# A transformer layer on one core: modulation, first norm and input projection in one block, with the large loads first

### What does this kernel compute?

```python
def _layer(x, cond, lp, w_router, b_router, ctx):
    mod = (jax.nn.silu(cond) @ lp['w_ada'] + lp['b_ada'])[:, None, :]
    sh1, sc1, g1, sh2, sc2, g2 = jnp.split(mod, 6, axis=-1)
    h = _rms_norm(x, lp['norm1']) * (1 + sc1) + sh1
    mix, new_ctx = _mixers(h, lp, ctx)          # begins with h @ lp['w_in']; attention adds the table rpb
    x = x + g1 * mix
    h = _rms_norm(x, lp['norm2']) * (1 + sc2) + sh2
    x = x + g2 * _moe(h, w_router, b_router, lp['w_gate'], lp['w_up'], lp['w_down'])
    return x, new_ctx
```

### What was edited?

The three stages become one, `stage_front`, so two barriers between them go. The weights of modulation are issued first, then the first weight group, the x tiles, the second group and most of the constants; the small vectors go through ScalarE's queue, four of them as rows that one transpose turns. Modulation's products go to four groups of 32 output partitions, and a product with a selecting matrix `pick` sums these and turns them. Squares move from ScalarE to VectorE. TensorE's program turns tile t + 1 and then multiplies unit t. The copy of the bias table is issued after the last weight group, and attention waits for it.

```diff
-STAGES = [stage_modulation, stage_norm1, stage_project, stage_heads, stage_attention,
+STAGES = [stage_front, stage_heads, stage_attention,
...
         def _(sp):
+            for n in range(NB):
+                sp.dma_start(s.ada_ring[n], w_ada[:, :, n * 512:(n + 1) * 512]).then_inc(ada_in[n], 16)
+            load_projection(sp, s, d, 0)
+            for t in range(NT):
+                src = d["x_prompt"][0] if t == 0 else d["x_sample"][0, (t - 1) * P:t * P, :]
+                sp.dma_start(s.x_all[:, t, :], src).then_inc(s.x_in[t], 16)
+            load_projection(sp, s, d, 1)
+            sp.dma_start(s.cst[:, FIRST_CST:CST_W], d["consts"][:, FIRST_CST:CST_W]).then_inc(consts_in, 16)
+            sp.wait_ge(turned, NT)
+            for g in range(2, len(GROUPS)):
                 if FREE_AFTER[g] is not None:
                     sp.wait_ge(product, last_of[FREE_AFTER[g]] + 1)
                 load_projection(sp, s, d, g)
+            sp.dma_start(d["rpb_rows"].rearrange("r (n w) -> r n w", w=RPB_W),
+                         d["rpb"][0].rearrange("h r w -> (h r) w").unsqueeze(1).to_broadcast([NA_H * 15, RPB_REP, RPB_W])).then_inc(s.rpb_stored, 16)
...
         def _(pool):
+            for t in range(NT):
+                pool.wait_ge(n_high, t + 1)
+                nc.gpsimd.tensor_tensor(tile_of_third(s.hT_low, t), tile_of_third(s.hT_whole, t),
+                                        tile_of_third(s.hT_high, t).bitcast(F32), ALU.subtract).then_inc(n_low, 1)
...
         def _(act):
+            split(0)
+            deviate(0)
+            deviate(1)
+            for t in range(NT):
+                if t + 2 < NT:
+                    deviate(t + 2)
+                if t == 0:
+                    act.wait_ge(mod_done, 3)
+                act.wait_ge(turned, t + 1)
...
+                    nc.scalar.activation(tile_of_third(s.hT_whole, t)[:, k], ps, ACT.Identity, bias=s.mod_b1[:, k, c:c + 1],
+                                         scale=s.mod_a1[:, k, c:c + 1]).then_inc(n_act, 1)
...
+                nc.scalar.copy(tile_of_third(s.hT_high, t), tile_of_third(s.hT_whole, t)).then_inc(n_high, 1)
+                if t == 6:
+                    split(1)
+                if t >= 2 and t % 2 == 0:
+                    evict(t - 2)
...
         def _(dve):
+            def square(t):
+                dve.wait_ge(s.x_in[t], 16)
...
+                nc.vector.scalar_tensor_tensor(s.junk1, s.x_all[:, t, :], 1.0, s.x_all[:, t, :], ALU.mult, ALU.mult,
+                                               accum_out=s.ss[:, t:t + 1]).then_inc(squared, 1)
...
+            square(0)
+            square(1)
+            split(0)
+            scale_rows(0)
+            dve.wait_ge(mod_done, 3)
+            for t in range(NT):
+                if t + 2 < NT:
+                    square(t + 2)
+                if t + 1 < NT:
+                    scale_rows(t + 1)
+                dve.wait_ge(turned, t + 1)
...
+                if t == 7:
+                    split(1)
+                if t >= 3 and t % 2 == 1:
+                    evict(t - 2)
...
         def _(pe):
+            def mod_rows(n):
+                pe.wait_ge(ada_in[n], 16)
+                if n >= 2:
+                    pe.wait_ge(partial_out, n - 1)
+                for k in range(KD):
+                    j = k % 4
+                    mm = nc.tensor.matmul(s.bank[n % 2][32 * j:32 * (j + 1), :], s.silu_wide[:, k, :], s.ada_ring[n][:, k, :],
+                                          start=(k < 4), stop=(k >= 4))
+                mm.then_inc(rows_done, 1)
...
+            for n in range(NB):
+                mod_rows(n)
+                if n >= 1:
+                    mod_turn(n - 1)
+            mod_turn(NB - 1)
+            turn(0)
+            for t in range(NT):
+                if t + 1 < NT:
+                    turn(t + 1)
...
+                unit(t)
+            for i in range(NT, len(units)):
+                unit(i)
```

More of the change, by code:

```diff
@@ L66 @@
 _at = 0
-for _name, _n in (("ident", P), ("tri_f", P), ("tri_b", P), ("block", P), ("ident64", HEAD), ("tri64", 3 * HEAD),
+for _name, _n in (("ident", P), ("pick", 2), ("tri_f", P), ("tri_b", P), ("block", P), ("ident64", HEAD), ("tri64", 3 * HEAD),
                   ("cap", 3 * HEAD), ("floor", 3 * HEAD), ("level", 6 * 3 * HEAD), ("colmask", GRID), ("before", P), ("ones", P),
@@ L72 @@
 CST_W = _at
+FIRST_CST = P + 2
 THIRD = N_TOK // 3
@@ L141, in views @@
     cst = lambda name, *shape: view(CST[name][0], *(shape or (CST[name][1],)))
+    s.pick = cst("pick")
     s.ident, s.tri_f, s.tri_b, s.block = cst("ident"), cst("tri_f"), cst("tri_b"), cst("block")
@@ L159, in views @@
     s.silu = view(at, KD, 2); at += 16
-    s.cond = view(at, KD, 2); at += 16
+    s.bias1 = view(at, 2 * KD); at += 16
     assert at <= 3072, at
     B = 3072
-    s.mod = view(B, 2 * D)
     s.ada_ring = [view(B + 2 * D + i * 4096, KD, 512) for i in range(ADA_EARLY)]
-    s.b_ada = view(30820, 2 * D)
+    s.mod_part = [view(35428 + 512 * i, 512) for i in range(2)]
+    s.vector_rows = view(36452, P)
+    s.silu_wide = view(36580, KD, 32)
+    s.junk1 = view(42232, D)
     s.hT_high = [parts(f"hT_high{i}", B + 3072 * i, KD, THIRD) for i in range(3)]
@@ L184, in views @@
     s.x_all = view(21604, NT, D)
-    s.xn_ring = [view(30820 + 1024 * i, D) for i in range(3)]
-    s.junk = view(33892, D)
     s.zero_rows = view(11776, D // 2)
@@ L299, in views, with stage_front @@
     s.big_a = view(37876, NT * DN_W)
-def stage_modulation(nc, s, d):
+def stage_front(nc, s, d):
     sem = s.sem
-    loaded, exp_done = sem("small_loaded"), sem("cond_exp_done")
+    ident_in, rows_in, consts_in, small_in = sem("ident_in"), sem("vector_rows_in"), sem("consts_in"), sem("small_in")
     ada_in = [sem(f"ada_in{i}") for i in range(ADA_EARLY)]
[L308 to L384, removed]
@@ L387, in stage_norm1 @@
[L387 to L430, removed]
-                nc.vector.tensor_scalar(s.xn_ring[t % 3], s.x_all[:, t, :], s.rstd[:, t:t + 1], None,
-                                        ALU.mult).then_inc(xn_ready, 1)
-            scale_rows(0)
-            scale_rows(1)
-            for t in range(NT):
-                if t + 2 < NT:
-                    scale_rows(t + 2)
-                dve.wait_ge(turned, t + 1)
-                c = 0 if t == 0 else 1
-                for k in range(KD // 2, KD):
-                    ps = place(t)[k // 4][:, (k % 4) * P:(k % 4 + 1) * P]
-                    nc.vector.tensor_scalar(tile_of_third(s.hT_whole, t)[:, k], ps, s.mod_a1[:, k, c:c + 1],
-                                            s.mod_b1[:, k, c:c + 1], ALU.mult, ALU.add).then_inc(dve_out, 1)
-        @block.tensor
-        def _(pe):
-            for t in range(NT):
-                pe.wait_ge(xn_ready, t + 1)
-                if t >= 2:
-                    pe.wait_ge(act_out, 4 * (t - 1))
-                    pe.wait_ge(dve_out, 4 * (t - 1))
-                for k in range(KD):
-                    tr = nc.tensor.transpose(place(t)[k // 4][:, (k % 4) * P:(k % 4 + 1) * P],
-                                             s.xn_ring[t % 3][:, k * P:(k + 1) * P], s.ident)
-                tr.then_inc(turned, 1)
@@ L459, in stage_project @@
-def stage_project(nc, s, d):
-    sem = s.sem
+    wide_set, vectors_turned, silu_done, vectors_out = sem("wide_set"), sem("vectors_turned"), sem("silu_done"), sem("vectors_out")
+    rows_done, partial_out, mod_turned, mod_chain, mod_done = [sem("mod_" + n) for n in ("rows_done", "partial_out", "turned", "chain", "done")]
+    eps_set, squared, std_done, rstd_done = sem("eps_set"), sem("n1_squared"), sem("n1_std"), sem("n1_rstd")
+    xn_ready, turned, n_act, n_dve, n_high, n_low = [sem("n1_" + n) for n in ("ready", "turned", "act_out", "dve_out", "high", "low")]
@@ L465, in stage_project @@
     taps_in, conv_chain, conv_done, conv_silu = sem("taps_in"), sem("conv_chain"), sem("conv_done"), sem("conv_silu")
+    w_ada = d["w_ada"][0].rearrange("(k p) n -> p k n", p=P)
+    NB = ADA_EARLY
+    NV = 3 * KD + 2 * KD
     NJ = CONV_ROW - 3
@@ L501, in out_of, with place @@
         return s.bank[i % 4][:, 0:(n if wc else GROUPS[g][1])]
+    def place(t):
+        return [s.bank[4 + 2 * (t % 2)], s.bank[5 + 2 * (t % 2)]]
+    vectors = s.bank[3][:, 0:NV]
     with nc.Block() as block:
@@ L505, in _ @@
         def _(sp):
-            with nc.allow_non_contiguous_dma(reason="conv taps onto partitions"):
-                for k in range(4):
-                    sp.dma_start(s.taps[:, :, k], d["dn_conv_w"][0, k].rearrange("(c p) -> p c", p=P)).then_inc(taps_in, 16)
-            for g in range(1, len(GROUPS)):
+            for n in range(NB):
[8 more added lines that the diff above has]
+            for g in range(2, len(GROUPS)):
                 if FREE_AFTER[g] is not None:
@@ L517, in _ @@
             sp.wait_ge(v_stored, 16)
+            sp.wait_ge(consts_in, 16)
         @block.gpsimd
         def _(pool):
+            pool.wait_ge(mod_turned, NB)
```

(136 more changed lines are left out.)

### What did one profiled run look like?

How to read it: one execution, slowest core, us unless ns; L and a number is a source line. 1 busy time by engine, 2 the same in 40 slices (tenths; PEclk the granted TensorE clock), 3 DMA queues, 4 the chain that set the end, 5 groups by cost and what they waited for, 6 DMA issues and landing times. The chain is left out here.

```text
span 1861.9 us, 34189 instructions
## 1 busy us (share of the span) xinstructions
PE 1554.6 (83%) x15034; PEld 1296.5 (70%) x15034; DVE 830.9 (45%) x1335; ACT 595.7 (32%) x898; POOL 235.6 (13%) x229
## 2 busy tenths in 40 slices
PE   6379999965999897999879994399999999999950
PEld 1279999964777644888744551398899889988940
DVE  0421244134666423555424344345564556455525
ACT  2321111134555601222121010345444535354511
POOL 0220000004110003664100002200000000000012
PEclk9679999976999989999989996699999999999975
DMA  9721011016410230000052118266666666666536
GB/s 315 42 69 45 1 46 46 29 24 153 117 21 2 92 138 30 7 3 4 3 196 56 46 68 260 47 226 233 215 231 226 225 218 236 226 217 225 193 114 237
DMA packets 134938, 227.18 MB, mean 122 GB/s; under 512 B 49762, under 2 KB 61026, under 8 KB 134658
## 3 DMA queue, kind: packets, MB, share of 16 engines
q1 hardware_dynamic: 120387, 174.62, 31.1%
q0 software_dynamic: 9792, 33.57, 4.9%
q10 hardware_dynamic: 4608, 16.78, 2.2%
HBM read 190.67 MB, written 35.26 MB: 121 GB/s over the span
## 5 line engine op out<-in xcount | busy, mean ns | idle before, releaser
L2341 PE MATMUL psum<-hgT_high,unit_high 128*128 128x256 f32 x1024 | 290.5, 284 | 2.0 <-ACT hgT_high L2251 2.0
L2342 PE MATMUL psum<-hgT_low,unit_high 128*128 128x256 f32 x1024 | 290.5, 284 | 0.0
L2343 PE MATMUL psum<-hgT_high,unit_low 128*128 128x256 f32 x1024 | 290.4, 284 | 0.0
L2296 DVE TENSOR_TENSOR unit_low<-arena,unit_high 128x2048 fp32r<-128x2048 f32 x96 | 214.3, 2287 | 78.3 <-ACT unit_high L2245 78.3
L2341 PEld LDWEIGHTS psum<-hgT_high,unit_high 128*128 128x128 f32 x1024 | 197.3, 193 | 3.0 <-ACT hgT_high L2251 2.4
L2245 ACT CAST unit_high<-arena 128x2048 fp32r<-128x2048 f32 x96 | 177.1, 1916 | 65.7 <-PEq L2652 56.2
L2342 PEld LDWEIGHTS psum<-hgT_low,unit_high 128*128 128x128 f32 x1024 | 197.2, 193 | 0.6
L2343 PEld LDWEIGHTS psum<-hgT_high,unit_low 128*128 128x128 f32 x1024 | 197.2, 193 | 0.0
L598 PE MATMUL psum<-w_high,hT_high 128*128 128x256 f32 (+3 forms) x504 | 142.9, 284 | 11.7 <-DVE w_low L555 11.7
L598 PE MATMUL psum<-w_high,hT_low 128*128 128x256 f32 (+3 forms) x504 | 143.4, 284 | 0.0
L598 PE MATMUL psum<-w_low,hT_high 128*128 128x256 f32 (+3 forms) x504 | 143.1, 284 | 0.0
(11 more groups left out here) (290 smaller groups left out, 2869.2 us busy)
## 6 DMA issues: line engine op xcount, KB each, us to landing
arena<-in_w_gate SPq DMA_DIRECT2D x32, 1024.0 KB, 9.4
arena<-in_w_up SPq DMA_DIRECT2D x32, 1024.0 KB, 5.4
arena<-in_w_down SPq DMA_DIRECT2D x32, 1024.0 KB, 8.0
arena<-in_w_ada SPq DMA_DIRECT2D x12, 2048.0 KB, 8.5
slot_rows<-arena ACTq DMA_DIRECT2D x32, 512.0 KB, 3.1
arena<-in_x_sample SPq DMA_DIRECT2D x16, 512.0 KB, 12.0
w_whole<-in_w_in SPq DMA_DIRECT2D x8, 1024.0 KB, 5.3
slot_rows<-arena POOLq DMA_DIRECT2D x14, 512.0 KB, 9.6
```

The costliest lines, as they stand in the source:

```text
L2296: nc.vector.tensor_tensor(s.unit_low[j % UNIT_X], s.unit_x[j % UNIT_X], s.unit_high[j % UNIT_H].bitcast(F32), ALU.subtract).then_inc(low_d ...
L2341: nc.tensor.matmul(out, w[0], x[0], start=first, stop=False)
L2342: nc.tensor.matmul(out, w[0], x[1], start=False, stop=False)
L2343: return nc.tensor.matmul(out, w[1], x[0], start=False, stop=last)
```

### How long did it take before?

| | us |
|---|---|
| median of 3 runs | 1863.24 (1862.81 to 1865.3) |
| span of the profiled execution | 1861.9 |
| TensorE busy | 1554.6 (83%) |
| VectorE busy | 830.9 (45%) |
| ScalarE busy | 595.7 (32%) |
| GpSimd busy | 235.6 (13%) |

### What was expected?

The prediction took the kernel to be bound, where the change acts, by a chain of starts. The ninth unit ending at about 87 instead of 138 saves 51 us, less one or two for a slow clock: 1814 us, between 1802 and 1830.

### Did it help?

New time over old: 0.9719, so faster.

The kernel takes 1812.12 us (median of 4 runs, 1810.59 to 1813.64) against 1863.23 on the same chip; the ratio is 0.9719 with a 95% interval of 0.9706 to 0.9733. That is 51 us less, where 1814 was forecast.

What follows compares the result with a forecast made beforehand.

Steps and rivals of the forecast that it cites:

- the point where the projection has all its tiles moves the end one for one: Projection: from the ninth unit's eviction, at 138.39 us before, TensorE runs without a gap, so moving that point moves the end.
- the copy's wait was worth 24 us and goes: Between modulation's end and the norm: 24 us of waiting for the bias table's copy go.
- the copy is free behind the last weights: Bias table's copy, 41.1 us to land: issued behind the last weights, it should finish under the projection's last fifteen units.
- issuing the large loads at once starts the tile loop sooner: Front loads: large loads at 390 GB/s take about 27 us, some 33 with small loads; unit 0 at about 46.
- column groups hardly count: Modulation's products: splitting them into column groups matters little, since at the old speed modulation would end near 38 us.
- a loop over two tiles sets the pace at 4.75 us per tile: Merged norm and projection: eviction 1.4, rounding 1.05, subtraction 2.5, unit 3.0, transposes 1.1, handovers 0.5; say 4.75 us per tile.
- the loop starts at 46 us and ends at 87: Tile loop: unit 0 at about 46 us, then eight tiles and one unit, ninth unit's end at about 87 instead of 138.
- a clock held at half through the loop and a copy still running at the projection's end: Loop and projection: half clock and late copy together cost the 51 us and more, about 1875 us; slower given 0.03.

### Why was the prediction right, and where one step was not?

The change saves 51 us (1863.23 to 1812.12) because the projection, which then keeps TensorE busy almost without a gap, reaches that state sooner: its ninth unit, the last one that has to wait for the norm, is evicted at 91.62 us instead of 138.39. The largest single part is the wait for the bias table's copy. Moving that copy alone, in the otherwise unchanged kernel before, took 22.3 us off (1862.36 to 1840.07).

- That the point where the projection has all its tiles moves the end one for one: right as far as the next stage. The ninth unit moved by 46.8 us and the next stage's first load by 47.1; in all eight kernels measured that load follows the ninth unit's eviction by 261.9 to 262.8 us. The stretch is not quite without a gap: TensorE is busy 256.8 of these 262.4 us before and 256.3 of 262.1 after, with a wait of 4.4 us for the last weights' split in both. The other 3.6 us of the profiled difference arose in stages that the change does not touch. The six other kernels also show a later gain, the difference of the spans less that at the next stage's first load, of 1.5 to 5.3 us against the one profile of the kernel before, whose timed runs spread from 1859.33 to 1865.91 us. No run isolates its cause, and it stays open.
- That the copy's wait was worth 24 us and goes: the mechanism is right, the size was 22.1 us where the norm starts. With the copy alone moved, the norm's first load was issued at 51.83 us instead of 73.94. The forecast counted the whole stretch from modulation's end (49.9 us) to that load; 0.75 us of it, the change of stages, stayed, and in that profile modulation itself ended 1.1 us later (51.1).
- That the copy is free behind the last weights: right, it landed at 326.4 us and is asked for at 383.47. Its place mattered little once no stage waited for it: with the copy put back ahead of the second weight group the kernel took 1814.94 us, with an interval that overlaps that of the change, and the weights behind it landed 1.8 us before they were used.
- That issuing the large loads at once starts the tile loop sooner: right. With the small loads ahead of them again, modulation's weights were issued at 7.24 us instead of 0.75, unit 0 came 3.9 us later and the ninth unit 5.9, and the kernel took 1820.68 us.
- That column groups hardly count, since modulation at its old speed would end near 38 us: wrong, and this is the step that failed. With the products in one chain of eight again, modulation ended at 43.19 us instead of 34.11, the ninth unit came 9.0 us later and the kernel took 1824.48 us. The forecast does not show how it came to 38; the products' old 29.14 us, moved up by the 9.75 us by which their weights are issued sooner, would end at 37.9. Measured, the first block of eight products took 9.1 us and the other three about 7.05 each. TensorE's program turns the sums of earlier blocks behind the second and third (about 0.9 us each) and behind the last (1.94), and that reckoning has no term for it. VectorE's first squares stand behind all that in its program, so every microsecond reached unit 0 (57.19 us instead of 48.10). With column groups a block takes 2.7 to 3.6 us, and each of the last three waits 1.4 to 1.9 us for its weights, so the loads set when the last block starts; its products and the turns behind it then take 7.2 us at a granted clock of 0.50 (1.2 GHz). The Trainium skill, "TensorE: Matmul & The Clock Gate", section "Part 3: Packing small matmuls — row/col tiling", has matmuls with outputs in distinct groups of 32 partitions run concurrently. The trace agrees: 3.64 us at a granted clock of 0.50 for the last block, against 7.05 at 1.00 in one chain.
- That a loop over two tiles sets the pace at 4.75 us per tile: right in kind, 4.91 measured (9.82 for two). The chain is eviction 1.51, rounding 1.05, subtraction 2.9, unit 3.0, transposes 1.04, and handovers. The amount of VectorE's work does not set the pace: with the squares back on ScalarE, which takes about 12 us of work from it, the nine units' stretch fell only from 43.5 to 41.9 us. That run also shows that the squares' move to VectorE was a loss: with it undone, unit 0 came 3.1 us sooner and the ninth unit 4.7, and the kernel took 1807.56 us. The overlap of norm and products is worth 12.5 us at the ninth unit: with all tiles turned before the first unit the kernel took 1825.67 us.
- That the loop starts at 46 us and ends at 87: too early, 48.10 and 91.62 measured. Unit 0 ran at a mean granted clock of 0.55 and took 5.1 us instead of 3.0, and the subtraction took 2.85 to 3.03 us in places where 2.5 was assumed. The forecast total came within 2 us by luck: this miss of 4.6 us, of which one or two had been taken off beforehand for the clock, and the 3.6 us from later stages nearly cancel.
- That a clock held at half through the loop and a copy still running at the projection's end could turn the change into a loss: neither came. The granted clock was 1.00 from 54 to 160 us, after unit 0, and the copy landed at 326.4 us, while the projection still evicted its products at 352.29.

Taken one at a time at the ninth unit, the copy (21.9), the interleaving (12.5), the column groups (9.0) and the order of the loads (5.9) make 49.3 us, and the squares' move takes 4.7 back: 44.6, against 46.8 for all of it. They account for most of the gain. No run prices the two stage boundaries that go, and the parts need not add exactly, since each was priced with the others in one state only.

### What carries over to other kernels?

A transfer that a stage waits for at its end, though its reader comes much later, costs its whole tail; hand its semaphore to the reader, and the place of the transfer hardly matters as long as what queues behind it is not needed sooner. When a front is merged, price each part by the chain that it joins: modulation's products in one chain, whose end had been hidden behind the copy's wait, came out on the path, with the turns between them, once that wait was gone and the loads came early. What the interleaving of a slow norm with products hides is found in one run, by putting the whole norm ahead of the products. And price each part of a bundle by itself: one part here, the squares' move, cost time inside a change that gained.

### What did the runs show of the hardware?

VectorE's scaling of a 128x1024 tile took 0.75 us alone and up to 2.95 us beside a GpSimd subtraction; with all tiles turned first, the subtractions beside its scalings of 2.85 us took 2.34 us. One waits for the other rather than both slowing. The Trainium skill, "SBUF — State Buffer", section "Who interferes with whom", says that GpSimd and a VectorE operation of this kind take a shared port pair for a whole instruction, and the one that comes second is blocked. The trace agrees: in the run with all tiles turned first, the scaling issued at 58.30 beside a subtraction that began at 58.26 ended at 61.15, 0.55 us after the subtraction (60.60).

Which of the two waits differs between runs, and the loop's length goes with it. In the kernel after, a scaling at 66.73 took 0.76 us and the subtraction at 66.78 took 2.91; with the copy ahead of the second weights, a scaling at 66.80 took 2.95 and the subtraction at 66.84 took 2.35. The stretch of nine units took 41.9 us where no scaling took 2.6 us or more (the squares on ScalarE), 43.4 to 43.5 where three did (the kernel after, and the products in one chain), 44.7 with four (the copy ahead) and 45.5 with five (the small loads ahead). No run changes this alone, so that it sets these differences is likely and not shown.

A load of 1 MB behind the copy of small rows held the issuing queue for 32.7 us, where the same load took 1.25 us to issue in the kernel after, so the constants behind it were issued at 61.48 us instead of 28.78: a slow transfer also delayed what its queue was to issue next.

The recorded clock of the first microseconds does not fit the durations: in the kernel after, modulation's first block took 3.64 us at a recorded 1.00 (2.4 GHz) and its last, of the same shape, 3.64 us at 0.50 (1.2 GHz).
